# Compressed attention's links moved between row tiles and convolution steps in a one-core decoder layer

### What is the reference?

```python
def compress(k_full, w1, w2, cmp_pos):        # blocks of 32 rows, stride 16; for keys and for values
    h = lax.conv_general_dilated(lhs, w_blk, (STRIDE,), 'VALID', ...)
    h = h + jnp.einsum('ld,ldh->h', cmp_pos, w_blk)
    h = jax.nn.gelu(h) @ w2
...
s_c = jnp.einsum('bgrqd,bgcd->bgrqc', qh, kc) * scale + tab[:, :, rel_bucket(d_c)]
p_c = masked_softmax(s_c, d_c >= 0)
o_c = jnp.einsum('bgrqc,bgcd->bgrqd', p_c, vc)
...
o = g[0] * o_c + g[1] * o_s + g[2] * o_w
```

### What does the change do?

On TensorE the keys' second product moves ahead of row groups 2 and 3, the scores ahead of groups 4 to 7 and of one convolution step, and the other row groups are spread between the remaining steps. The turning of the probabilities is put ahead of the last convolution step. Row groups 4 to 11 all use PSUM banks 2 and 3. ScalarE takes the compressed exponential after row group 4, where it came after group 10; VectorE takes its odd groups between the links.

```diff
--- before.py
+++ after.py
@@ -2050,7 +2050,7 @@
             sp.wait_ge(natp_out, 32)
 
         def nat_bank(k):
-            return k % 4 if k < 8 else 2 + k % 2
+            return k if k < 4 else 2 + k % 2
 
         def nat_pe(pe, k0, k1):
 
@@ -2058,7 +2058,7 @@
                 t, tiles, dst = NATG[k]
                 n = P if t < 4 else TS
                 if k >= 4:
-                    pe.wait_ge((nat_a, nat_d)[k % 2], k // 2 - 1 if k < 8 else k // 2)
+                    pe.wait_ge((nat_a, nat_d)[k % 2], k // 2)
                 for q, m in enumerate(tiles):
                     mm = nc.tensor.transpose(ps[0:n, nat_bank(k), q * P:(q + 1) * P], QT[:, m, t * P:t * P + n], IDN[:, :])
                 mm.then_inc(nat_t, 1)
@@ -2129,25 +2129,29 @@
                     mm.then_inc(spn_t, 1)
             pe.wait_ge(exs_ready, 1)
             conv_pe(pe, 1, 0, 2)
-            nat_pe(pe, 0, 4)
+            nat_pe(pe, 0, 2)
             pe.wait_ge(phi2_full, 64)
             pe.wait_ge(hg_ready, 1)
             nc.tensor.matmul(ps[:, 6, 0:CP], W2K[:, :], HG[:, NB * CS:NB * CS + CP], start=True, stop=True)
             nc.tensor.matmul(ps[:, 4, 0:NB * CS], W2K[:, :], HG[:, 0:NB * CS], start=True, stop=True).then_inc(cmp2, 1)
-            conv_pe(pe, 1, 2, 4)
-            nat_pe(pe, 4, 8)
-            pe.wait_ge(nat_a, 3)
-            pe.wait_ge(nat_d, 3)
+            nat_pe(pe, 2, 4)
+            conv_pe(pe, 1, 2, 3)
+            pe.wait_ge(nat_a, 1)
+            pe.wait_ge(nat_d, 1)
             pe.wait_ge(cmp_d, KC_READY)
             for r in range(REP):
                 for t in range(4):
                     o = (r % 2) * 256 + t * 64
                     mm = nc.tensor.matmul(ps[:, r // 2, o:o + 64], QT[:, 4 + r, t * P:(t + 1) * P], KCP[:, :], start=True, stop=True)
             mm.then_inc(cmp_pe, 1)
-            for q in range(2):
-                conv_pe(pe, 1, 4 + 2 * q, 6 + 2 * q)
-                nat_pe(pe, 8 + 2 * q, 10 + 2 * q)
-            conv_pe(pe, 1, 8, LP)
+            nat_pe(pe, 4, 6)
+            conv_pe(pe, 1, 3, 8)
+            nat_pe(pe, 6, 8)
+            conv_pe(pe, 1, 8, 9)
+            nat_pe(pe, 8, 10)
+            conv_pe(pe, 1, 9, 11)
+            nat_pe(pe, 10, 12)
+            conv_pe(pe, 1, 11, LP - 1)
             pe.wait_ge(nat_a, NA_ALL)
             pe.wait_ge(nat_d, ND_ALL)
             pe.wait_ge(cmp_d, CP_READY)
@@ -2155,6 +2159,7 @@
                 mm = nc.tensor.transpose(ps[:, 2 + h // 4, (h % 4) * P:(h % 4 + 1) * P],
                                          v1["PCX"][:, h * P:(h + 1) * P], IDN[:, :])
             mm.then_inc(cmp_pe, 1)
+            conv_pe(pe, 1, LP - 1, LP)
 
             def scores(u, br):
                 r, t = step(u)
@@ -2376,10 +2381,11 @@
             nc.scalar.activation(EXS.rearrange("p g b t -> p (g b t)"), ps[:, 5, 0:480], ACT.Copy).then_inc(exs_ready, 1)
             compress_evac(act, 1, 0, 3, NB)
             compress_gelu(act, 0)
-            nat_act(act, 0, 12)
+            nat_act(act, 0, 6)
             act.wait_ge(cmp_d, CX_READY)
             nc.scalar.activation(PCX[:, :, :, :].rearrange("p h t c -> p (h t c)"),
                                  PCX[:, :, :, :].rearrange("p h t c -> p (h t c)"), ACT.Exp).then_inc(ct2_ready, 1)
+            nat_act(act, 6, 12)
             compress_gelu(act, 1)
             def exps(u, i0=0, i1=4):
                 r, t = step(u)
@@ -2518,8 +2524,6 @@
             for g in range(NG):
                 nc.vector.tensor_copy(KCP[64 * g:64 * g + 64, 32 * g:32 * g + CP], ps[64 * g:64 * g + 64, 6, 0:CP])
             nc.vector.tensor_copy(KCS[:, 0:NB * CS], ps[:, 4, 0:NB * CS]).then_inc(cmp_d, 1)
-            nat_dve(dve, 4, 8)
-
             dve.wait_ge(cmp_pe, CS_MM)
             for r in range(REP):
                 src = ps[:, r // 2, (r % 2) * 256:(r % 2) * 256 + 256].rearrange("p (t g c) -> p g t c", t=4, g=2)
@@ -2529,14 +2533,16 @@
             nc.vector.drain()
             nc.vector.tensor_tensor(PCX[:, :, :, :], NM8[:, :, :].unsqueeze(3).to_broadcast([P, NH, 4, 32]), PCX[:, :, :, :],
                                     ALU.subtract).then_inc(cmp_d, 1)
-            nat_dve(dve, 8, 12)
+            nat_dve(dve, 4, 8)
             dve.wait_ge(ct2_ready, 1)
             nc.vector.tensor_reduce(SUMC[:, :, :], PCX[:, :, :, :], AX.X, ALU.add)
             nc.vector.drain()
+            nat_dve(dve, 8, 10)
             nc.vector.reciprocal(WC[:, :, :], SUMC[:, :, :])
             nc.vector.scalar_tensor_tensor(out=v1["PCX"][:, :], in0=RAW[:, 0, :], scalar=BIG / 10, in1=v1["PCX"][:, :],
                                            op0=ALU.is_lt, op1=ALU.mult)
             nc.vector.drain()
+            nat_dve(dve, 10, 12)
             nc.vector.tensor_tensor(WC[:, :, :], WC[:, :, :], GN[:, 0], ALU.mult)
             nc.vector.drain()
             nc.vector.tensor_tensor(PCX[:, :, :, :], PCX[:, :, :, :], WC[:, :, :].unsqueeze(3).to_broadcast([P, NH, 4, 32]),
```

### What does the profiler show before the change?

One profiled execution on the slowest core, in us unless ns is written; L12 is line 12 of the kernel. 1 busy time (PEld: TensorE's weight loads), 2 busy tenths in 40 slices (PEclk: granted clock), 3 DMA queues, 4 the chain that ended last, 5 costly groups with the idle time before them and its releaser, 6 DMA issues.

```text
span 1256.1 us, 25111 instructions
## 1 busy us (share of the span) xinstructions
PE 1214.4 (97%) x9240; PEld 1081.9 (86%) x9240; DVE 828.1 (66%) x1514; ACT 585.7 (47%) x1051; POOL 193.3 (15%) x379
## 2 busy tenths in 40 slices
PE   5999999999999999999989998999999999999997
PEld 3899999999999999996556667989999999978775
DVE  2787778776433375242588866598888888733466
ACT  2365555555211144353466655246555565523443
POOL 3000000000000037642291060041000000140000
PEclk9999999999999989999999999989999999999999
DMA  9935555555722255668251074633333333384564
GB/s 289 286 105 182 156 180 162 175 168 161 239 85 80 79 132 116 156 167 250 65 133 54 2 215 124 200 99 97 93 101 101 92 90 89 114 281 130 166 185 126
DMA packets 222258, 179.85 MB, mean 143 GB/s; under 512 B 48200, under 2 KB 199544, under 8 KB 222089
## 3 DMA queue, kind: packets, MB, share of 16 engines
q1 hardware_dynamic: 215265, 160.28, 43.5%
q0 software_dynamic: 6896, 18.35, 4.9%
HBM read 169.47 MB, written 13.35 MB: 146 GB/s over the span
## 4 chain that ended last, share of the span: by engine, by line
PE 87%; DVE 6%; ACT 3%; DMA 2%; issue 1%; DVEq 1%; SPq 0%; ACTq 0%
PE ps L1488 34%; PE ps L366 21%; PE ps L1089 9%; PE ps L325 3%; PE ps L3012 2%; PE ps L1659 2%; PE ps L2176 1%; PE ps L3000 1%; PE ps L2193 1%; PE ps L308 1%; DMA AW<-in_w_ffn_out_dram 1%; PE ps L1711 1%; PE ps L2285 1%; PE ps L2166 1%; DMA AR<-in_x_sample_dram 1%
## 5 line engine op out<-in xcount | busy, mean ns | idle before, releaser
L1488 PE MATMUL ps<-UH,WH 128*128 128x288 f32 x640 | 190.5, 298 | 1.3 <-DVE RS L1586 1.3
L1488 PE MATMUL ps<-UH,WL 128*128 128x288 f32 x640 | 188.7, 295 | 0.0
L1488 PE MATMUL ps<-UL,WH 128*128 128x288 f32 x640 | 188.4, 294 | 0.0
L1488 PE MATMUL ps<-TB,WH 128*128 128x288 f32 x800 | 161.7, 294 | 0.0
L1436 DVE TENSOR_TENSOR WL<-RAW,WH 128x512 fp32r<-128x512 f32 x160 | 110.0, 687 | 34.6 <-ACT WH L1431 34.5
L1488 PEld LDWEIGHTS ps<-TB,WH 128*128 128x128 f32 x800 | 128.3, 187 | 0.0
L1488 PEld LDWEIGHTS ps<-UH,WH 128*128 128x128 f32 x640 | 120.1, 188 | 8.0 <-DVE T L1573 3.7
L285 DVE TENSOR_TENSOR WL<-RAW,WH 128x1024 fp32r<-128x1024 f32 x52 | 65.2, 1256 | 83.7 <-ACT WH L281 81.8
L1488 PEld LDWEIGHTS ps<-UL,WH 128*128 128x128 f32 x640 | 120.2, 188 | 0.0
L1488 PEld LDWEIGHTS ps<-UH,WL 128*128 128x128 f32 x640 | 120.1, 188 | 0.0
L281 ACT ACTIVATE WH<-RAW 128x1024 fp32r<-128x1024 f32 x53 | 55.9, 1057 | 137.7 <-PE ps L366 126.3
(11 more groups left out here) (465 smaller groups left out, 2675.7 us busy)
## 6 DMA issues: line engine op xcount, KB each, us to landing
AW<-in_w_ada_dram SPq DMA_DIRECT2D x42, 512.0 KB, 4.5
RAW<-in_w_ffn_in_dram SPq DMA_DIRECT2D x80, 256.0 KB, 2.9
RAW<-in_w_ffn_out_dram SPq DMA_DIRECT2D x36, 512.0 KB, 3.8
RAW<-in_w_ffn_in_dram SPq DMA_DIRECT2D x28, 512.0 KB, 3.9
AR<-in_w_ada_dram SPq DMA_DIRECT2D x7, 1024.0 KB, 11.8
RAW<-in_w_ffn_out_dram SPq DMA_DIRECT2D x16, 448.0 KB, 3.7
AR<-in_w_ada_dram SPq DMA_DIRECT2D x14, 512.0 KB, 6.4
RAW<-in_w_in_dram SPq DMA_DIRECT2D x28, 256.0 KB, 4.2
```

The costliest lines, as they stand in the source:

```text
L1488: mm = nc.tensor.matmul(acc(bank), W[g % 4][:, k * P:(k + 1) * P], R[:, k, :], start=(k == 0 and z == 0 and i in (0, 1, 3)), stop=(k == HK ...
```

### How fast was the old version?

| | before |
|---|---|
| median of three runs | 1254.68 us (1253.42 to 1255.3) |
| profiled execution, its own time | 1257.72 us |
| its span | 1256.1 us |
| TensorE busy | 1214.4 us (97% of the span) |
| VectorE busy | 828.1 us (66%) |
| ScalarE busy | 585.7 us (47%) |
| share of the chain that ended last | TensorE 87%, VectorE 6%, ScalarE 3% |

### Did it help?

Run time stayed within half a per cent, up by 0.20%.

The kernel takes 1257.15 us after the change (1252.94 to 1259.42 in 18 runs) against 1254.43 us before (1251.72 to 1258.26 in 18 runs): 2.7 us more, a ratio of 1.0020 with a 95% interval from 1.0010 to 1.0029. It is slower, by about 0.2%.

What follows compares the result with a forecast made beforehand. The prediction took the chain from the last convolution step through gelu and exponentials to the first turn as the bound: 1.06 + 0.6 us later, less 0.4 us waiting, mostly reaching the end; 1254.7 + 1.2 = 1255.9 us, range 1252.8 to 1258.4.

Steps and rivals of the forecast that it cites:

- The wait for the probabilities goes away: On TensorE ahead of the turning: the 1.18 us idle for the compressed probabilities can be removed, as scores move up about 1.5 us.
- The last step ends later: Last value convolution step: ends near 633.3 us, not 631.65, from 1.06 us of turning plus an estimated 0.6 us idle.
- The first turn comes about 1.3 us later: Start of the loop: about 1.7 us of delay less 0.4 us of ScalarE waiting puts the first turn near 642.2 us.
- Most of the delay reaches the end and nothing is added: Loop behind the first turn: engines hand work to each other, so most delay reaches the end, 1.2 us on the total.
- The rival of the forecast: Row groups 4 to 11: TensorE stalls three or four times, some 0.7 us each; 1258.2 us with delayed gelu; slower: chance 0.24.

### Why was the prediction right in its direction and wrong in its size?

The kernel was forecast at 1255.9 us, 1.2 us over its old time, as no change that counts. It took 1257.15 us, 2.7 us over the kernel before (ratio 1.0020, interval 1.0010 to 1.0029). That this lies within the forecast range of 1252.8 to 1258.4 us is in part luck: TensorE's clock was not in the sum, and what was named as the way to some 1258 us did not happen. The main cause is the last of the 16 value convolution steps: the change puts the turning of the probabilities ahead of it, so the values' gelu and the first turn of the attention loop come later, TensorE has nothing to do ahead of that turn for 2.5 us, and its granted clock falls from 2.4 to 1.2 GHz behind it. With the last step alone put back ahead of the turning, and all else left as changed, the kernel took 1255.05 us, where the changed kernel took 1258.05 us on the same chip and the old one 1253.73 us; with that one move made in the old kernel, and nothing else, it took 1259.45 us. Times within an execution are counted below from the first value step, the first of the 16 convolution steps.

- **The wait for the probabilities goes away: right, and worth nothing.** TensorE idled 1.18 us ahead of the turning before the change and does not idle there after it. What set the end was the chain from the last value step through gelu, the exponential's table and the first exponentials to the first turn.
- **The last step ends later: right in kind, 0.4 us short.** The forecast had 1.06 us for the turning and an estimated 0.6 us of new idle time ahead of the scores. The idle time measured 0.60 us. The gelu started 2.0 us later, 25.9 us behind the first value step in place of 23.9. The turning ahead of the step is 1.2 us of it, as the kernel with the step put back shows (24.8 us); the remaining 0.9 us is the 0.60 us and about 0.3 us spread over the pieces of the new order.
- **The first turn comes about 1.3 us later: it was 1.7 us.** ScalarE's 0.37 us of waiting ahead of its first exponential went as forecast: the table's load ends at 633.47 us (632.19 + 1.28) and the exponential starts at 633.48 us.
- **Most of the delay reaches the end and nothing is added: this step failed.** The forecast had only shifts in it and no price for the idle time itself. TensorE's idle time ahead of the first turn grew from 0.80 to 2.52 us, and the granted clock was 0.50 from about 36 to 42.5 us behind the first value step in both profiles of the changed kernel, and 1.00 there in both profiles of the old one; behind the first turn 46 matmuls were done in 8.50 us in place of 72 in 8.54 us. With 16 transposes without use in that idle time the clock stayed at 1.00 in the loop, and the kernel took 1254.96 us, 3.1 us less than the changed kernel on the same chip, and not to be told from the old one (ratio 1.0003, 0.9986 to 1.0020). So of the 4.3 us that the change cost on that chip, about 3.1 went when TensorE was kept busy, though the turning still stands ahead of the last step. These medians are of eleven and twelve runs, and the two intervals against the old kernel overlap from 1.0014 to 1.0020; the mean granted clock of all runs moved the same way, from 0.985 to 0.988. The Trainium skill, page "TensorE: Matmul & The Clock Gate", Part 1, says that the throttled state is the default and that activity releases it; the traces agree, with 0.50 behind the idle 2.52 us and 1.00 behind 0.63 us.
- **The rival of the forecast, stalls at the two PSUM banks that eight row groups share, did not happen.** From the first value step to the end of the last one TensorE was busy for 25.22 of 25.83 us after the change, and the 0.60 us ahead of the scores is the rest (start and end, length, TensorE's busy time, then the columns of the other engines, the clock at 1.00, and DMA):

```profile
603.86:629.69 25.83, 25.22 (x148) 13.09 (x148) 13.48 (x21) 7.96 (x11) 13.93 (x24) 1.00 0.28 79
```

The two profiles that reach the first value step together (605.68 us for the old kernel, 605.63 us for the changed one) give the sum of the difference. From that step to the first turn it is 1.7 us (34.68 - 32.96), in the loop 1.3 us (80.56 - 79.24), in the sample stage, the work on the sample rows behind the loop, 3.1 us (57.45 - 54.35), and behind it 0.4 us: together 6.6 us to rounding, as the spans have it (1259.4 - 1252.8). The 3.1 us of the sample stage are a half clock from 165.4 to 172.2 us behind the first value step, which both profiles of the changed kernel have and neither of the old one has; with 15 transposes without use in the idle gaps ahead of it the clock stayed at 1.00 there and the stage took 54.4 us. The change has no instruction in that stage. The kernels with the last step put back, with the turning early alone, and with the first gap filled have a shorter half clock there, and 55.9 to 56.0 us.

The profiled executions differ by 6.6 us, but the medians of all runs by 2.7 and 4.3 us. The mean granted clock of each run shows why. It was 0.984 in both profiled executions of the changed kernel, but 0.988 or more in 5 of its 30 runs, and 0.988 or more in 44 of 66 runs of the old kernel; so the changed kernel spends more time at half clock in most of its runs, not in all, and often less than in its profiles. At the same granted clock the two kernels took the same time: at 0.989 the old kernel took 1254.0 us (mean of 32 runs) and the changed one 1253.3 us (4 runs), at 0.986 the old one 1256.8 us and the changed one 1257.0 us (11 runs each). The loss thus goes with the clock, and the 1.7 us by which the first turn comes later show no clear cost of their own. The clock is on record to three digits and the runs at 0.989 are few, so a cost of up to about 1 us stays possible.

What stays open: with the sample stage filled the kernel took 1256.35 us, and its interval overlaps the changed kernel's; how much of the median belongs to the sample stage isn't settled, nor is why a change in the loop's start moves the clock 130 us later. Whether the length of the idle time alone brings the clock down, or also its place and the sparse work around it, was not separated.

### What carries over to other kernels?

When an engine waits on something early, first ask which chain starts at its *last* instruction of the block: here ScalarE's gelu, table load and exponentials hung on the last convolution step, and moving a 1 us piece ahead of it cost more than the 1.18 us wait that it hid. A wait of TensorE that grows from 0.8 to 2.5 us is not priced by its own length: look at the granted clock behind it. Harmless work put into such a gap is a cheap way to tell the clock's part of a loss from the delay's, as it changes the one and leaves the other. And where the mean granted clock of every run is on record, compare runs of the same clock: here that took away the difference between the kernels.

### What did the runs show of the hardware that was not expected?

- The granted clock fell at the same places in two profiles of the same kernel: 52.9 to 56.3 us behind the first value step in both of the kernel before, and about 35.8 to 42.6, 56.2 to 59.6 and 165.5 to 172.3 us in both of the kernel after, though that step started 2.2 and 1.8 us apart.
- More work made the kernel faster: 16 unused transposes, 1.97 us of TensorE time, took 3.1 us off the median (1258.05 to 1254.96 us).
- How long the clock fell went with the idle time ahead of the first turn: no half clock right behind 0.63, 0.80 and 0.83 us, about 3 us of it behind 1.67 us, and about 7 us behind 2.52 and 2.53 us (three kernels, four profiles).
- The switch of ScalarE's table cost its 1.28 us and nothing visible beside it: gelu ended at 632.17 us, the load started at 632.19 us and the exponential at 633.48 us. The Trainium skill, page "ScalarE: Activation LUTs", section "What ACT_TABLE_LOAD costs", gives about 1283 ns for the load and about 1380 ns for a drain beside it; the first agrees with this trace, and the second isn't in it.
